# A block's output product, residual and norm on eight cores: the residual of one half under the product of the other, squares summed in groups

## The chip, the cores and the metric

One Trainium2 chip; the same program runs on its 8 cores at once (two dies of four cores). The metric is device time in microseconds of the slowest core; the median of the runs counts.

## What the reference computes

Two transformer blocks, one after the other, on one sequence of T = 1024 tokens with D = 1024 channels. Only the end of the first block's token mixer and the start of its feed-forward part matter here:

```python
mix = concat([y_a, y_b], -1) @ w_out           # output product, 1024 x 1024
h = x + rms_norm(mix, post_mix_g)              # first norm, residual
f = rms_norm(h, pre_ffn_g) @ w_up              # second norm, up product, 1024 x 5632
```

with `rms_norm(z, g) = z * rsqrt(mean(z * z) + eps) * g`, the mean over the 1024 channels.

## The kernel before

Channels lie on partitions: a tensor of 1024 channels is 8 column tiles (`KT = 8`) of 128 partitions by 1024 tokens. `HALVES` cuts the tokens into two halves of 512 (`HT`), called `b = 0, 1`.

An accurate product is made of three fp32r passes: operands are split into a high part (a rounded copy) and a low part (what is left), and hi x hi, hi x lo and lo x hi are summed in PSUM. Weights come in units of 512 KB. SyncE loads unit `n` into `w_raw[n % 2]` once unit `n - 2` is split (`w_ready`). GpSimd (`split`) makes the low part (L714) and, unless `n` is in `ACT_HIGHS`, the high part before it (L700); ScalarE makes the other high parts in `weight_high` (L2360). Either waits until TensorE has used unit `n - 2` (`w_used`). Each engine has its own instruction list in a fixed order, and a wait holds up all that is behind it.

The stretch around the change, in TensorE's order:

- the recurrence over 16 chunks of 64 tokens, its products on 64x64 tiles of the array (L858, L877, L891), filled up with the half of the output product whose input is `y_a`; those results go to DRAM (`o_scr`);
- the group norm of the tokens of `b = 1` (means and variances L991, L995), while the output product of `b = 0` runs;
- the output product for `y_b` (L1100): for each half 8 column tiles of 12 passes, a unit of weights for two tiles, `U_OUT1+8` to `+11` for `b = 0` and `+12` to `+15` for `b = 1`. VectorE adds each tile to what comes back from `o_scr` (`summed`, L1795), between the group norm's steps by `OUT_SUMS`; TensorE reuses a bank four tiles later;
- the first norm: ScalarE squares each sum (`half_square`, L2522), TensorE multiplies the square by a matrix of ones and sums over the tiles in PSUM (`half_sum`, L1087, a plain fp32 product of two records); ScalarE takes Ln and Exp (`half_root`, L2529, L2531). VectorE then scales (L1819), adds `x` (L1824, `h`), ScalarE makes the high part of `h` times the gain (`high`, L2537) and VectorE the low part (`low`, L1519). This is `half_residuals` on VectorE and `half_norms` on ScalarE;
- `first_units` (L1147): the first two units of the up product (`U_FFN1 = U_OUT1+16`, and `+17`), for `b = 0` and then `b = 1`, with the squares of `h` and their products of ones between them for the second norm, whose factor is applied after the product;
- the rest of the feed-forward part (L741, L1130): `U_FFN1+2` and on, up products and down products.

Two residual tiles of `b = 0` (`early = 2`) stand between VectorE's sums of `b = 1` (`added(1, m)`); the others come after the last sum. The last residual of the block (`q = 2`) uses the same functions with 5 such tiles. `x` is loaded again into `h` by `x_reload` (L660), 8 loads of 512 KB behind unit `U_OUT1+15`, once the group norm no longer uses the memory of `h`.

## Time and profile before

| | |
|---|---|
| runs | 1722.88, 1725.63, 1813.72 us; median 1725.63 |
| profiled execution | 1732.99 us, span of its slowest core (core 4) 1731.2 us |
| cores | spans 1719.0 to 1731.2 us, granted TensorE clock 0.986 to 0.993 |
| busy on core 4 | TensorE 97%, VectorE 60%, ScalarE 30%, GpSimd 23% |
| lines of this stretch | L1100 192 passes; L1087 128 records for all four norms; L1147 96 passes |

Times of rows count from the start of the span. In a row "x4" is the number of instructions merged. A pass's own duration includes its way through the array, so what it costs a busy TensorE is the distance to the next start. The granted clock is 1.00 at 2.4 GHz and 0.50 at 1.2 GHz.

### The profile page before, as it was taken

What the parts mean: (1) busy time and instruction counts of PE and PEld (TensorE: products, weight loads), DVE (VectorE), ACT (ScalarE), POOL (GpSimd) and SP (SyncE); (2) the same over time, 40 slices, a digit from 0 to 9 for tenths busy, and PEclk for the clock granted to TensorE, in tenths of its full rate; (3) what the DMA queues carried; (4) which work ended last, traced back from release to release, by engine and by line L of the source; (5) the groups of instructions that cost most, each with busy time, mean ns of one, the idle gap of its engine ahead of it and who ended that gap; (6) DMA issues with size and microseconds to landing.
All of it is one profiled execution on the core that took longest, in us unless ns stands there. A gap on an engine that the chain in (4) does not pass through costs nothing.

```text
span 1731.2 us, 24714 instructions; the slowest of 8 cores (1719.0 to 1731.2 us)
## 1 busy us (share of the span) xinstructions
PE 1678.3 (97%) x10684; PEld 1304.6 (75%) x10684; DVE 1043.0 (60%) x1114; ACT 520.7 (30%) x693; POOL 403.5 (23%) x162
## 2 busy tenths in 40 slices
PE   7999999998999999999999999999999999999997
PEld 5777788877776568888888888888886678666775
DVE  6566889633356687557557566566565842223787
ACT  5443311233344441111111111111113530043676
POOL 2444332222323412222222222222221064000000
PEclk9999999999999999999999999999999999999899
DMA  5122353544434401111111111111111011673992
GB/s 188 47 92 94 101 154 110 144 127 138 123 88 172 144 25 49 49 49 49 49 49 49 49 49 49 49 49 46 45 46 47 13 51 72 211 275 113 335 334 108
DMA packets 77084, 174.58 MB, mean 101 GB/s; under 512 B 26408, under 2 KB 32936, under 8 KB 76976
## 3 DMA queue, kind: packets, MB, share of 16 engines
q1 hardware_dynamic: 48496, 149.50, 26.8%
q10 hardware_dynamic: 28480, 23.50, 4.3%
q8 instruction: 85, 1.39, 0.3%
q14 instruction: 23, 0.19, 0.0%
HBM read 153.55 MB, written 19.40 MB: 100 GB/s over the span
## 4 chain that ended last, share of the span: by engine, by line
PE 89%; DVE 6%; issue 2%; ACT 2%; POOL 1%; DMA 0%; SPq 0%; DVEq 0%; ACTq 0%; POOLq 0%
PE ps L741 41%; PE ps L1130 13%; PE ps L1203 5%; PE ps L1415 4%; PE ps L1277 3%; PE ps L955 3%; PE ps L858 3%; PE ps L1087 2%; PE ps L1100 2%; PE ps L891 1%; PE ps L1291 1%; PE ps L798 1%; PE ps L1225 1%; DVE own_lo L1518 1%; PE ps L1330 1%
## 5 line engine op out<-in xcount | busy, mean ns | idle before, releaser
L714 POOL TENSOR_TENSOR w_lo<-w_raw,w_hi 128x1024 fp32r<-128x1024 f32 x117 | 293.9, 2512 | 703.0 <-ACT w_hi L2360 700.1
L741 PE MATMUL ps<-u_hi,w_hi 128*128 128x512 f32 x1072 | 336.6, 395 | 12.1 <-DVE w_lo L1518 9.7
L741 PE MATMUL ps<-u_lo,w_hi 128*128 128x512 f32 x1072 | 331.8, 391 | 0.0
L741 PE MATMUL ps<-u_hi,w_lo 128*128 128x512 f32 x1072 | 331.1, 390 | 0.0
L741 PEld LDWEIGHTS ps<-u_hi,w_hi 128*128 128x128 f32 x1072 | 200.9, 188 | 61.8 <-DVE w_lo L1518 10.1
L741 PEld LDWEIGHTS ps<-u_lo,w_hi 128*128 128x128 f32 x1072 | 202.3, 189 | 42.6
L741 PEld LDWEIGHTS ps<-u_hi,w_lo 128*128 128x128 f32 x1072 | 202.1, 188 | 42.5
L2360 ACT ACTIVATE w_hi<-w_raw 128x1024 fp32r<-128x1024 f32 x79 | 83.5, 1059 | 349.8 <-PE ps L741 238.6
L700 POOL TENSOR_TENSOR w_hi<-w_raw,cst 128x1024 fp32r<-128x1024 f32 x38 | 98.2, 2583 | 333.0 <-PE ps L741 141.7
L1887 DVE TENSOR_TENSOR o<-o,ps 128x1024 f32<-128x1024 f32 x72 | 87.5, 1216 | 44.2 <-PE ps L1130 43.7
L1130 PE MATMUL ps<-f_hi,w_hi 128*128 128x512 f32 x320 | 99.7, 393 | 0.2
L1130 PE MATMUL ps<-f_lo,w_hi 128*128 128x512 f32 x320 | 98.6, 389 | 0.0
L1130 PE MATMUL ps<-f_hi,w_lo 128*128 128x512 f32 x320 | 98.6, 389 | 0.0
L1518 DVE TENSOR_TENSOR own_lo<-ring,own_hi 128x1024 fp32r<-128x1024 f32 x71 | 83.6, 1221 | 16.6 <-ACT own_hi L2715 15.2
L1892 DVE TENSOR_TENSOR fpg<-ps,rs 128x1024 f32<-128x1024 f32 x22 | 27.0, 1225 | 100.7 <-PE ps L741 100.5
L2715 ACT ACTIVATE own_hi<-ring 128x1024 fp32r<-128x1024 f32 x71 | 72.9, 1057 | 17.4 <-PE ps L1415 17.3
L1896 DVE TENSOR_TENSOR fpu<-ps,rs 128x1024 f32<-128x1024 f32 x22 | 27.0, 1225 | 84.2 <-PE ps L741 84.2
L2575 ACT ACTIVATE f_hi<-sq 128x1024 fp32r<-128x1024 f32 x21 | 22.3, 1061 | 177.0 <-DVE sq L1938 177.0
L1130 PEld LDWEIGHTS ps<-f_hi,w_hi 128*128 128x128 f32 x320 | 59.3, 188 | 16.2 <-DVE o L1887 4.0
L1130 PEld LDWEIGHTS ps<-f_hi,w_lo 128*128 128x128 f32 x320 | 60.1, 188 | 12.6
L1130 PEld LDWEIGHTS ps<-f_lo,w_hi 128*128 128x128 f32 x320 | 60.1, 188 | 12.6
L1867 DVE TENSOR_SCALAR sums<-fpg,par 128x1024 f32<-128x1024 f32 x22 | 62.5, 2841 | 0.8
(360 smaller groups left out, 2869.9 us busy)
## 6 DMA issues: line engine op xcount, KB each, us to landing
w_raw<-weights SPq DMA_DIRECT2D x120, 512.0 KB, 3.5
ring<-own_weights SPq DMA_DIRECT2D x114, 512.0 KB, 8.6
x<-xT SPq DMA_DIRECT2D x8, 512.0 KB, 12.0
o_scr<-o_st ACTq DMA_DIRECT2D x16, 256.0 KB, 4.3
o<-o_scr SPq DMA_DIRECT2D x4, 1024.0 KB, 8.3
h<-xT SPq DMA_DIRECT2D x8, 512.0 KB, 10.5
bon_scr<-q ACTq DMA_DIRECT2D x4, 512.0 KB, 2.7
kap_scr<-k_st ACTq DMA_DIRECT2D x4, 512.0 KB, 2.7
```

Of the source, the lines that this page charges most:

```text
L700: return nc.gpsimd.tensor_tensor(dst, src, ones, ALU.mult)
L714: nc.gpsimd.tensor_tensor(lo[:], w_raw[s][:], hi[:].bitcast(F32), ALU.subtract).then_inc(w_ready, 1)
L741: ins = mm(acc[:, c], w[s][:, k, :], x[:, c], start=start and j == 0, stop=stop and j == 2)
L858: ins = mm(dst[half_of(hh ^ across), j, :], a(r, j), b(r, j), start=t == 0, stop=t == len(terms) - 1)
L1130: ins = mm(ps[2 + m % 2][:, c], w[u % 2][:, 4 * t + g, :], x[:, b, c], start=t + q == 0, stop=t == 1 and q == 2)
L1203: ins = mm(in2_tile(j)[:, c], w[:, k, :], x[:, k, c], start=k == 0 and q == 0, stop=k == KT - 1 and q == 2)
L1415: ins = mm(acc[:, c], x[:, k, :], w[:, c], start=first and k + j == 0, stop=last and k == KT - 1 and j == 2)
L1518: return V.tensor_tensor(dst, src, hi.bitcast(F32), ALU.subtract)
L1867: V.tensor_scalar(dst[:], src[:, 2:], par[:, bass.ds(tile_ + fc + 4 * NF1, 1)], par[:, bass.ds(tile_ + PAR["ffn_conv_b"], 1)], ALU.mult, A ...
L1887: V.tensor_tensor(o1[:, m, :], o1[:, m, :], ps[2 + m % 2][:], ALU.add).then_inc(*d_fa.inc(f"add{m}"))
L2360: A(weights_at(n)[0][:], w_raw[n % 2][:], ACT.Copy).then_inc(*a_wh.inc("hi"))
L2715: A(own_hi[split_place(n) % HB][:], ring[n % RING][:], ACT.Copy).then_inc(*a_wh.inc("hi"))
```

## The change

Three things change together.

1. The order of the residual. `EARLY` gives six tiles of `b = 0` in place of two between VectorE's sums of `b = 1`. The root of the first half (`half_root(0)`) comes after the second square of `b = 1`, in place of the third, and the first half's squares are moved on ScalarE between the group norm's high parts. `x` is reloaded in 16 halves: tiles 5 to 7 and the second reload of `o_scr` behind unit `+11`, the others behind units `+14` and `+15`.
2. The squares of both norms. `group_sums` multiplies four squares by 32 columns of ones each, at `tile_position=(0, 32 * j)`, so the sums of tiles j and j + 4 land on PSUM partitions 32j to 32j+31. After two groups ScalarE copies the bank with scale 1/32 to `group_sum` (`grouped`), and `whole_sum` adds the four sums by one product with the full matrix of ones. Four more tiles for squares are used.
3. High parts of units `+14` to `+17` are made by ScalarE in place of GpSimd.

```diff
-ROOT_AT = (2, 4)
+EARLY = (6, 5)
+
+SUMS_BEHIND = {(0, 7): [(0, 0)], (1, 0): [(0, 1)], (1, 1): [(0, 2)], (1, 4): [(1, 0)]}
-OUT1_HIGHS = range(U_OUT1 + KT + 2, U_OUT1 + KT + 6)
+OUT1_HIGHS = range(U_OUT1 + KT + 2, U_FFN1 + 2)
...
+        def square_index(q, b, m):
+            return 2 * KT + 2 * m + b if q == 1 else KT * (2 * q + b) + m
+        def square_slot(q, b, m):
+            i = square_index(q, b, m)
+            return half_tile[i % 4] if q > 1 or i % 8 < 4 else more_tile[i % 4]
+        def group_index(q, b, g):
+            return 4 + 2 * g + b if q else 2 * b + g
...
-                if k == KT + 4:
+                if k == KT + 3:
                     sums_reload(1)
+                    sp.wait_ge(*a_r.at(NCH - 1, "out", 1))
+                    sp.wait_ge(*d_r.at(NCH - 1, "s", 1))
+                    sp.wait_ge(*a_gt.at(2 * NP - 1, "ev"))
+                    for b in range(2):
+                        x_reload(range(5, KT), b)
+                if k == KT + 6:
+                    sp.wait_ge(*d_gl.at(2 * NP - 1, "lo"))
+                    x_reload(range(5), 0)
                 if k == KT + 7:
-                    x_reload()
+                    x_reload(range(5), 1)
...
+            def x_reload(tiles, b):
+                for m in tiles:
+                    if b:
+                        sp.wait_ge(x_ld[m], 32)
+                    sp.dma_start(h[:, m, HALVES[b]], x_in[m][:, HALVES[b]]).then_inc(x_ld[m], 16)
...
+            def group_sums(q, b, g):
+                if g == 0:
+                    pe.wait_ge(*((half_var, b + 1) if q else a_gl.at(2 * NP - 1, "ln")))
+                for j in range(4):
+                    m = 4 * g + j
+                    pe.wait_ge(half_sq, square_index(q, b, m) + 1)
+                    ins = mm(ps[3][32 * j:32 * j + 32, HALVES[b]], ptile("ones")[:, 0:32], square_slot(q, b, m), start=g == 0, stop=g == 1,
+                             tile_position=(0, 32 * j))
+                ins.then_inc(half_added, 1)
+            def whole_sum(q, b):
+                pe.wait_ge(half_grouped, 2 * q + b + 1)
+                mm(ps[3][:, HALVES[b]], ptile("ones"), group_sum[:], start=True, stop=True).then_inc(half_whole, 1)
...
                     ins.then_inc(*((w_used, 1) if m % 2 else p_o1.inc("m")))
-                    if b and m < NP:
-                        for k in (2 * m, 2 * m + 1):
-                            half_sum(0, 0, k)
-            for m in range(KT):
-                half_sum(0, 1, m)
+                    for c, g in SUMS_BEHIND.get((b, m), ()):
+                        if g == 2:
+                            whole_sum(0, c)
+                        else:
+                            group_sums(0, c, g)
...
-                            if j == 0:
-                                half_sum(q, b, k)
+                            if (b, j) == (0, 0) and k == 0:
+                                group_sums(0, 1, 1)
+                            if (b, j) == (0, 0) and k == 2:
+                                whole_sum(0, 1)
+                            if (b, j) == (1, 0) and k == 3:
+                                group_sums(1, 0, 0)
+                                group_sums(1, 1, 0)
+                            if (b, j) == (1, 1) and k == 0:
+                                group_sums(1, 0, 1)
+                                group_sums(1, 1, 1)
+                            if (b, j) == (1, 1) and k in (2, 4):
+                                whole_sum(1, k // 2 - 1)
...
+                if q < 2 and i > 7:
+                    act.wait_ge(half_added, (i - 8) // 4 + 1 if i < 24 else group_index(1, 1, 0) + 1)
...
+                def grouped(q, b):
+                    act.wait_ge(half_added, group_index(q, b, 1) + 1)
+                    if q or b:
+                        act.wait_ge(half_whole, 2 * q + b)
+                    A(group_sum[:], ps[3][:, HALVES[b]], ACT.Copy, scale=1.0 / 32).then_inc(half_grouped, 1)
+                weight_high(OUT1_HIGHS[0])
+                normed_hi(1, 0)
+                half_square(0, 0, 0)
+                weight_high(OUT1_HIGHS[1])
+                normed_hi(1, 1)
+                half_square(0, 0, 1)
+                for q in range(2):
+                    act.wait_ge(o_out[q], 16 * KT)
+                half_square(0, 0, 2)
+                weight_high(OUT1_HIGHS[2])
+                normed_hi(1, 2)
+                half_square(0, 0, 3)
+                half_square(0, 0, 4)
+                normed_hi(1, 3)
+                weight_high(OUT1_HIGHS[3])
+                for m in range(5, KT):
+                    half_square(0, 0, m)
+                half_square(0, 1, 0)
+                weight_high(OUT1_HIGHS[4])
+                grouped(0, 0)
+                half_square(0, 1, 1)
+                half_root(0, ps[3][:, HALVES[0]], HALVES[0], d_h1)
+                for m in range(2, KT):
+                    high(0, m - 2)
+                    half_square(0, 1, m)
+                    if m % 2 == 0 and m < 6:
+                        weight_high(OUT1_HIGHS[4 + m // 2])
+                grouped(0, 1)
+                high(0, KT - 2)
+                weight_high(OUT1_HIGHS[7])
+                half_root(1, ps[3][:, HALVES[1]], HALVES[1], d_h1)
+                high(0, KT - 1)
                 for m in range(KT):
                     high(1, m)
+                    half_square(1, 0, m)
+                    half_square(1, 1, m)
+                for b in range(2):
+                    grouped(1, b)
+                half_root(2, ps[3][:], slice(0, T), d_h1)
```

## Rows read from the trace of the kernel before

**Rows 1.** The page, section 4: shares of the chain that ended last

```profile
PE 89%; DVE 6%; issue 2%; ACT 2%; POOL 1%; DMA 0%; SPq 0%; DVEq 0%; ACTq 0%; POOLq 0%
```

**Rows 2.** The chain of waits, 528 to 640 us: start us, us, what

```profile
547.57 1.20 DVE o L1795 x2
...
551.98 1.05 ACT w_hi L2360
...
560.70 1.72 PE ps L1087 x4
...
582.06 2.40 DVE o L1819
...
606.11 0.68 DVE u_lo L1519
...
610.22 6.14 PE ps L1147 x27
...
628.16 1.13 ACT rs L2529
...
632.92 2.36 POOL w_lo L714
...
635.41 4.81 PE ps L741 x13
```

**Rows 3.** Windows of core 4: busy time by engine, granted clock, DMA share, GB/s

```profile
586.80:595.40 8.60, 6.58 (x17) 2.64 (x16) 8.39 (x8) 4.38 (x8) 5.21 (x2) 1.00 0.35 122
...
633.60:640.00 6.40, 4.59 (x13) 3.67 (x14) 6.29 (x5) 1.50 (x2) 1.67 (x1) 0.73 0.25 82
```

**Rows 4.** Timeline of PE: start us, us, what, [idle before <- releaser]

```profile
556.09 0.50 PE L1100 MATMUL ps<-m_hi,w_hi 128*128 128x512 f32 x1 [3.29 <-POOL w_lo L714]
...
557.14 0.63 PE L1100 MATMUL ps<-m_lo,w_hi 128*128 128x512 f32 x1
557.56 0.63 PE L1100 MATMUL ps<-m_hi,w_lo 128*128 128x512 f32 x1
...
594.82 0.70 PE L1087 MATMUL ps<-sums,cst 128*128 128x512 f32 x1 [2.02 <-ACT sums L2522]
```

**Rows 5.** Timeline of DVE in the residual

```profile
602.45 0.74 DVE L1819 SCALAR_TENSOR_TENSOR o<-o,par,rs 128x512 f32<-128x512 f32 x1
603.29 0.69 DVE L1824 TENSOR_TENSOR h<-h,o 128x512 f32<-128x512 f32 x1
603.90 0.74 DVE L1519 SCALAR_TENSOR_TENSOR u_lo<-h,par,u_hi 128x512 fp32r<-128x512 f32 x1
```

**Rows 6.** Timeline of ACT: half of a root, a high part of u2

```profile
576.62 0.63 ACT L2531 ACTIVATE rs<-rs 128x512 f32<-128x512 f32 x1
...
601.90 0.72 ACT L2537 ACTIVATE u_hi<-h,par 128x512 fp32r<-128x512 f32 x1 [0.87 <-DVE h L1824]
```

**Rows 7.** Timeline of PE in the recurrence: 64x64 tiles, and the switch to them

```profile
506.11 0.22 PE L891 MATMUL ps<-cst,bet 64*64 64x64 f32 x1
506.12 0.22 PE L858 MATMUL ps<-s_m,kap_r 64*64 64x64 f32 x1
...
506.17 0.22 PE L891 MATMUL ps<-cst,bet 64*64 64x64 f32 x1
...
514.37 0.40 PE L955 MATMUL ps<-ya_hi,w_lo 128*128 128x512 f32 x1
514.70 0.33 PE L858 MATMUL ps<-s_m,kap_r 64*64 64x64 f32 x4
```

**Rows 8.** Timeline of POOL and DVE beside each other

```profile
537.81 2.70 POOL L714 TENSOR_TENSOR w_lo<-w_raw,w_hi 128x1024 fp32r<-128x1024 f32 x1 [9.73 <-ACT w_hi L2360]
...
538.19 2.87 DVE L1518 TENSOR_TENSOR m_lo<-gn_t,m_hi 128x512 fp32r<-128x512 f32 x1
```

**Rows 9.** Timeline of SP, and the page's section 6

```profile
558.76 5.77 SPq L660 DMA_DIRECT2D h<-xT  x8
...
h<-xT SPq DMA_DIRECT2D x8, 512.0 KB, 10.5
```

More of the change, by code:

```diff
@@ L385, in build_program @@
         half_sq, half_added, half_var, half_rs = sem("half_squared"), sem("half_added"), sem("half_var"), sem("half_rs")
+        half_grouped, half_whole = sem("half_grouped"), sem("half_whole")
         half_tile = [t[:, c] for t in (sq, sums) for c in (slice(0, HT), slice(HT, T))]
+        more_tile = [at(f"square{j}", [P, HT], A4 + 16 + 2 * j)[:] for j in range(4)]
+        group_sum = at("group_sum", [P, HT], A4 + 24)
+        GROUPED = 2 * 2 * 2
+        def square_index(q, b, m):
[5 more added lines that the diff above has]
+            return 4 + 2 * g + b if q else 2 * b + g
         setup_done = sem("setup_done")
@@ L1131, in joint_down, with first_units @@
                     ins.then_inc(w_used if g == 3 else dn1, 1)
-            def first_units(n0, q, xh, xl, st_lo):
+            def first_units():
                 for b in range(2):
                     for j in range(2):
-                        n = n0 + j
+                        n = U_FFN1 + j
                         pe.wait_ge(w_ready, n + 1)
-                        if j:
-                            pe.wait_ge(half_var, b + 1 + (q - 1) // 2 * 3)
-                        elif b == 0 and q == 1:
-                            pe.wait_ge(*d_o1.at(2 * KT - 1, "add"))
+                        pe.wait_ge(*d_o1.at(KT + 4 + 2 * b + j, "add"))
                         for k in range(KT):
                             if j == 0:
-                                pe.wait_ge(*st_lo.at(KT * b + k, "lo"))
-                            for i, (w, x) in enumerate(((w_hi, xh), (w_hi, xl), (w_lo, xh))):
+                                pe.wait_ge(*d_h1l.at(KT * b + k, "lo"))
+                            for i, (w, x) in enumerate(((w_hi, u2_hi), (w_hi, u2_lo), (w_lo, u2_hi))):
                                 ins = mm(ps[j][:, HALVES[b]], w[n % 2][:, k, :], x[:, k, HALVES[b]], start=k + i == 0, stop=k == KT - 1 and i == 2)
@@ L2506, in _ @@
             factors(1, range(NP))
-            weight_high(OUT1_HIGHS[0])
-            normed_hi(1, 0)
-            normed_hi(1, 1)
-            weight_high(OUT1_HIGHS[1])
-            for i in (2, 3):
-                normed_hi(1, i)
-            for n in OUT1_HIGHS[2:]:
-                weight_high(n)
-            def half_square(q, b, m):
-                i = KT * (2 * q + b) + m
-                if i > 3:
-                    act.wait_ge(half_added, i - 3)
+            def half_square(q, b, m):
+                i = square_index(q, b, m)
+                if q > 1 and i > 4 * KT + 3:
+                    act.wait_ge(half_added, GROUPED + i - 4 * KT - 3)
+                if q < 2 and i > 7:
+                    act.wait_ge(half_added, (i - 8) // 4 + 1 if i < 24 else group_index(1, 1, 0) + 1)
                 if q % 2 == 0:
                     act.wait_ge(*(d_f_last if q else d_o1).at(KT * b + m, "add"))
-                A(half_tile[i % 4], (h if q % 2 else o1)[:, m, HALVES[b]], ACT.Square).then_inc(half_sq, 1)
+                A(square_slot(q, b, m), (h if q % 2 else o1)[:, m, HALVES[b]], ACT.Square).then_inc(half_sq, 1)
             def half_root(k, bank, c, st):
-                act.wait_ge(half_added, 4 * KT * (k // 3) + KT * (1, 2, 4)[k % 3])
+                if k > 2:
+                    act.wait_ge(half_added, GROUPED + KT * (1, 2, 4)[k - 3])
+                else:
+                    act.wait_ge(half_whole, (1, 2, 4)[k])
                 if k % 3 == 2:
@@ L2531, in half_root, with first_norms @@
                 A(rs[:, c], rs[:, c], ACT.Exp, scale=-0.5).then_inc(half_rs, 1)
-            def half_norms(q, bank, st, a_st, hi, gain):
+            def first_norms():
                 def high(b, m):
-                    act.wait_ge(*st.at(KT * b + m, "res"))
-                    A(hi[:, m, HALVES[b]], h[:, m, HALVES[b]], ACT.Copy, scale=pcol(gain, m)).then_inc(*a_st.inc("hi"))
-                k = 3 * q // 2
-                for m in range(KT):
-                    half_square(q, 0, m)
-                for m in range(KT):
-                    half_square(q, 1, m)
-                    if m == ROOT_AT[q // 2]:
-                        half_root(k, bank[0], HALVES[0], st)
-                    if m >= KT - 3 and m < KT - 1:
-                        high(0, m - KT + 3)
-                for m in range(KT):
-                    if m > 1:
-                        high(0, m)
-                    half_square(q + 1, 0, m)
-                    if m == 2:
-                        half_root(k + 1, bank[1], HALVES[1], st)
+                    act.wait_ge(*d_h1.at(KT * b + m, "res"))
+                    A(u2_hi[:, m, HALVES[b]], h[:, m, HALVES[b]], ACT.Copy, scale=pcol("pre_ffn_g", m)).then_inc(*a_h1.inc("hi"))
+                def grouped(q, b):
[35 more added lines that the diff above has]
+                high(0, KT - 1)
```

19 lines of the change are left out of this document (7 added, 12 removed).

## The prediction

> **What bounds the kernel now.** I read the cores and clock first (all eight within 12 us, table above), then the shares of the chain that ended last: TensorE carries 89% of it, VectorE 6% [rows 1]. So an edit pays only where that chain can be cut, and I went to the chain between the end of the recurrence and the second pair of up products [rows 2]. The reader is to see three stretches there. First TensorE with the output product; then, from 582.06 to 606.11 us, VectorE with the first half's residual; then TensorE again, where products of squares stand between the fp32r products, up to the root at 628.16, its Exp, the table load, unit U_FFN1+2's high and low parts, and the up product at 635.41. The windows show the same: ahead of the first up product TensorE is busy for 6.58 of 8.60 us, VectorE for 8.39 [rows 3]. TensorE stands still for 3.29 and 2.02 us [rows 4], and for 6.40 - 4.59 = 1.8 us before L741 [rows 3], and after the first of these it runs at the lower of its two clock levels: starts 0.42 us apart in place of 0.227 [rows 2, 4].
>
> The unit costs: an fp32r pass of 512 columns takes 6.14 / 27 = 0.227 us, so 12 passes (one column tile of the output product for one half) take 2.73 us, and 3 passes (one k of a first unit) 0.68. Two products of squares, four records, take 1.72, so one takes 0.86 [rows 2]. On VectorE one residual takes 603.90 - 602.45 = 1.45 us for its two operations and the low part 0.68 [rows 5]; one sum takes 1.20 / 2 = 0.60 [rows 2]. On ScalarE a copy or half of a root takes 0.63, a high part of u2 0.72 [rows 6], a weight's high part 1.05 [rows 2].
>
> **Products of squares.** 32 products of 0.86 = 27.5 us become 8 groups of four and 4 added products. If four column tiles run at once a group lasts as long as one product: 12 x 0.86 = 10.3 us, 17.2 less. The trace has no product 32 columns wide over 128 rows. The nearest rows are the recurrence's 64x64 tiles: records of L891 and L858, two of each, start within 0.01 us of 506.11 and the next four at 506.17, 0.06 us later, so four tiles, two column groups among them, do run at once [rows 7]. Bounds for a group: 0.86 (all together, also the least it can be), 1.72 (two at a time) and 3.44 (in turn). I take 0.86. Going from 128-wide to tiled products, the next start is 514.70 - 514.37 = 0.33 us later, 0.10 more than 0.227 [rows 7]; I charge one switch in and one out, 0.2 to 0.35, say 0.3, on each of 6 excursions (the four of the second norm go in pairs), 1.8 us in all. So TensorE has 17.2 - 1.8 = 15.4 us less to do. That is not the gain, because VectorE sets the pace of this stretch.
>
> The Trainium skill, TensorE: Matmul & The Clock Gate, Measured speedup vs the span model, gives 3.07x for four row tiles and 2.38x for three column tiles at 512 columns. By that a group would be an estimated 3.44 / 3.07 = 1.12 us, and the total below would grow by 0.26 x 16.2 / 2.58 = 1.6 us. No row here has such tiles.
>
> **Second half's start.** Unit U_OUT1+12 is late now: its high part runs at 551.98 behind the second half's group norm on ScalarE, and TensorE waits 3.29 us for the low part, to 556.09 [rows 2, 4]. In the new order the high part goes ahead of normed_hi(1, 2). It may start when unit +10 is used, two tiles before the first half's end: 552.80 - 2 x 2.73 = 547.3. High 548.4, low 551.0 (2.36 to 2.70 us on GpSimd [rows 2, 8]). But VectorE has seven passes of the group norm left, and an operation with two operands in SBUF stands behind a GpSimd split: L1518 took 2.87 us, where a pass of that kind takes 0.74 [rows 5], beside a split that ran 537.81 to 540.51 [rows 8]. So VectorE loses about 2.1 us. Its list after 547.57 (two sums 1.20, four norm steps 2.6, a low part, two sums, the last low part: 5.6 + 0.7) then ends at 547.57 + 6.3 + 2.1 = 555.9. TensorE runs the first group (0.86 + 0.3) from 552.8, starts the half at 554.0, waits at its last k for 555.9 and ends tile 0 at 556.6, where it ended at 560.70: 4.1 us earlier. If GpSimd's next split beats that last low part, it comes 2.4 us later.
>
> **Added waits.** The second group waits for the square of the last sum (557.3). Tile 1 ends near 561.2. Then TensorE itself waits at whole_sum(0, 0): ScalarE has weight_high(U_OUT1+14) ahead of the copy, and that needs the unit tile 1 has just finished: 1.05 + 0.63 + about 0.3 for the hand-overs, 2.0 us with the whole TensorE queue behind. Product 0.86, root 2 x 0.63 and its hand-overs: VectorE's first residual starts at 565.7, against 582.06.
>
> **Residual under the output product.** From 565.7 VectorE has 16 residuals (23.2), 16 low parts (10.9) and 6 sums (3.6): 37.7 us. The splits of units +15 and +16 fall into it: 2.1 each, 4.2. (Four high parts move from GpSimd to ScalarE, so half as many passes can collide; the split of unit +14 falls into VectorE's wait. On GpSimd only the next split stands behind the new waits for ScalarE.) Each tile costs VectorE 1.45 + 0.68 + 0.60 = 2.73, as much as TensorE, so it falls behind by the collisions, and the last sum lands near 586. TensorE has started its first up product at 582.0, does one k and waits 4 us for the last square. That is longer than the 3.29 after which the clock fell, so I charge a fall: it lasted some 3.5 us (557.14 to 560.70 [rows 2, 4]) and gives half, about 1.6 us to the second root. Last square 586.6, group 587.9, two k 1.4, whole sum 0.9, clock 1.6, root and last high part with hand-overs 2.5: the first half's last low part may start at 594.3. VectorE has by then done 8 residuals, 7 low parts and 6 sums, 20.0 us, and 4.2 of collisions, and is free at 589.9: it waits 4.4. In the second half ScalarE's squares of tile 4 wait for TensorE's pair of groups behind k = 3, and high parts stand behind them: 1.3, and 0.9 for the last high part. Sum: 565.7 + 37.7 + 4.2 + 4.4 + 2.2 = 614.2 for the last low part. Behind it on TensorE: k = 7 0.7, one k 0.7, two groups 2.0, two k 1.4, a whole sum 0.9, two k 1.4, a whole sum 0.9, hand-over 0.2: root at 622.4, where it was at 628.16 [rows 2]. The squares' tail is longer than now, where every product of squares stands right behind its k.
>
> From the root on nothing changes: Exp, table, high, low, up product at 635.41 [rows 2], each 5.8 us earlier. TensorE's shorter list does not help, it waits there 5 us for that low part in place of 1.8.
>
> **Queue of loads.** The x loads become 16 halves. Now eight issues take 5.77 us and land 10.5 us after issue [rows 9], so 16 issues take up to 11.5. Tiles 5 to 7 and the second reload go on SyncE's queue ahead of unit +12's load, behind unit +11's; the second halves wait 10.5 us for the landing of the first, an estimate of 541 for the last issue, when unit +12's load is due anyway (its pace is unit +10's low part, ending 540.51 [rows 8]). Cost 0 to 1 us, hidden as long as it lands by 547.3. The reload no longer competes with it. The rest goes behind unit +14's load, needed at 570 or later. I take nothing; if unit +12 were 3 us late, the 4.1 us above would be down to about 1.
>
> **Total.** -5.8 us. The profiled execution took 1732.99 us, so it becomes 1727.2; the median of the three runs was 1725.63, 7.4 lower, so 1719.8. The second norm keeps its split of five tiles and its single products; only offsets change there, at no cost.
>
> **Rivals.** (a) The tiles run in turn: 2.58 us more a group. Four groups lie fully on the chain (10.3), the first has 0.7 us of slack (1.9), the pair behind k = 3 has 1.2 (4.0): 16.2 more, net +10.4, 1736.0, slower. It decides from 0.86 + 5.8 / 16.2 x 2.58 = 1.8 us a group. Against it speak the 64x64 rows [rows 7]; for it, that they have 64 rows each, not 128. Chance 0.07. (b) Two at a time: 5.4 more, 1725.2, no change. Chance 0.09. (c) Late high parts: the low part beaten by a split (2.4) and another fall of the clock at the 2.0 us wait (1.8, since the wait of 2.02 us left the clock at 1.00 and the one of 1.8 stands in a window at 0.73 [rows 3, 4]): 1724.0. Chance 0.2. (d) Collisions and clock cost nothing (4.2 and 1.6), and 1.4 of VectorE's wait for the root goes too: 1712.6. For it, splits that fall into waits cost nothing; against it, VectorE lost the race before [rows 8]. Chance 0.16. The forecast keeps 0.48. That the change does not do what it says would show as (a) too: the products are fewer only if they overlap.
>
> **Range.** (b), (c) and (d) belong in it, (a) mostly not. Low end: (d) less 1.4 us, half of what lies between the runs of 1722.88 and 1725.63: 1711. High end: (b) and (c) partly together, 1725.2 + 4, hence 1729. About 2% (34 us) is what a measurement here can tell from no change; only a case that no row shows gets there, so 0.01 on either side and 0.98 within.
>
> **What would show it.** In the new trace: records of a group starting within 0.01 us, their second ones 0.43 later; the second half's first tile ended near 556.6; TensorE waiting about 2 us for ScalarE's copy after tile 1; the first residual at 565.7; the last sum near 586 with TensorE waiting 4 us; the root near 622.4; TensorE idle about 5 us before L741's successor. It is wrong if group records follow each other by 0.43, if the first residual starts past 569, or if VectorE's list from there takes much more or less than 48.5 us.

## The result, and the profile after

The changed kernel takes 1717.68 us (median of 7 runs, 1716.51 to 1721.46), the kernel before 1725.63 (1722.73 to 1920.17). The ratio is 0.9967, 95% interval 0.9955 to 0.9979: a gain of 0.2 to 0.45%, or 3.6 to 7.8 us. Forecast: 1719.8, range 1711 to 1729. Ratios leave out executions in which one die ran at a lower clock, so they are used below and not single medians; all are to the kernel before. The profiled execution took 1721.46 us; its core 3 (span 1719.6) is shown unless another is named.

The page's shares of the chain are almost those of before: TensorE gave up 2% and no other engine took the end over [rows 1].

```profile
PE 87%; DVE 6%; issue 2%; ACT 2%; POOL 1%; DMA 1%; SPq 0%; DVEq 0%; ACTq 0%; POOLq 0%
```

The chain of waits over the stretch of [rows 2] (start us, us, what):

```profile
557.29 1.70 DVE m_lo L1571
559.03 0.96 PE ps L1146 x3
559.99 1.34 PE ps L1126 x8
...
565.99 1.14 PE ps L1133 x2
567.16 0.70 ACT rs L2579
568.54 0.76 DVE o L1872
...
589.09 1.05 PE ps L1126 x2
590.14 1.60 PE ps L1190 x6
591.74 0.87 PE ps L1133 x2
592.63 0.70 ACT rs L2579
...
606.41 1.90 PE ps L1126 x16
608.33 1.15 ACT sq L2569 x2
610.13 0.75 DVE u_lo L1572
...
613.06 3.91 PE ps L1190 x9
...
623.55 1.12 ACT rs L2579
...
628.30 2.35 POOL w_lo L743
630.78 9.29 PE ps L770 x27
```

The reader is to see a new shape: groups (L1126), whole sums (L1133) and roots (L2579) stand between VectorE's pieces, where before one block of VectorE from 582.06 to 606.11 stood ahead of the up products. At 608.33 ScalarE's squares wait for groups and VectorE's low part waits for ScalarE: a hand-over in a circle of three engines. Nine passes from 613.06 take 3.91 us, where 9 x 0.227 = 2.04 would do: TensorE's clock has fallen there.

Absolute times of two executions can't be subtracted, as the cores come to the second output product at different times. So I set each core's marks against its first pass (530.45 us on the core shown before, 532.33 here), and take the median over eight cores. The roots are the starts of `half_root(0)`, `(1)` and `(2)` on ScalarE. The last column ends at the first pass of unit U_IN2, the next transformer block's first product ("the third block's first product" in an expectation below); it holds the rest of the feed-forward part:

| us from the output product's first pass | first residual | root 1 | root 2 | root 3 | first pass of unit U_FFN1+2 | from there to the first pass of unit U_IN2 |
|---|---|---|---|---|---|---|
| before | 51.60 | 45.44 | 66.38 | 97.68 | 104.93 | 714.63 |
| after | 34.88 | 33.49 | 58.96 | 90.26 | 97.49 | 716.82 |
| one tile for all | 39.58 | 38.19 | 65.42 | 106.54 | 113.77 | 716.64 |
| wide products, in blocks | 37.63 | 36.27 | 60.54 | 98.30 | 105.54 | 716.14 |
| wide products, scattered | 37.63 | 36.27 | 60.54 | 90.35 | 97.60 | 714.58 |
| residual late | 46.35 | 33.52 | 59.40 | 97.72 | 104.95 | 716.50 |
| before, unit +12 first | 47.70 | 41.54 | 62.49 | 93.80 | 101.05 | 716.21 |
| copy first | 33.60 | 32.23 | 57.40 | 88.93 | 96.16 | 716.33 |
| high parts on GpSimd | 33.51 | 32.14 | 71.48 | 102.78 | 110.01 | 716.58 |
| next high part early | 34.97 | 33.58 | 59.05 | 90.45 | 95.26 | 716.05 |
| all three edits | 33.60 | 32.23 | 57.33 | 87.85 | 92.67 | 715.44 |
| load first | 33.58 | 32.21 | 57.31 | 88.21 | 93.03 | 716.14 |
| half norm early | 33.71 | 32.33 | 57.43 | 84.59 | 89.41 | 715.34 |
| both of these | 33.59 | 32.22 | 57.34 | 84.47 | 89.28 | 714.64 |

So the changed stretch gained 104.93 - 97.49 = 7.4 us, and the stretch behind it gave 2.2 back: net 5.2, inside the interval. From unit U_IN2 to the end the execution shown for before took 378.6 us (median of its cores) and the thirteen others 370.4 to 372.5, the kernel before with one swap among them (372.3); that difference belongs to one execution and not to the change. Where the 2.2 went stands in the up product (windows: length, busy time by engine, clock, DMA share, GB/s; then TensorE's timeline):

```profile
584.60:595.50 10.90, 9.05 (x32) 4.42 (x30) 8.51 (x14) 6.57 (x10) 2.41 (x1) 1.00 0.09 38
628.38:634.78 6.40, 4.00 (x10) 3.16 (x11) 6.33 (x4) 0.92 (x1) 2.25 (x1) 0.64 0.29 82
```

```profile
630.78 1.19 PE L770 MATMUL ps<-u_hi,w_hi 128*128 128x512 f32 x2 [5.21 <-POOL w_lo L743]
631.77 1.05 PE L770 MATMUL ps<-u_lo,w_hi 128*128 128x512 f32 x2
632.62 1.05 PE L770 MATMUL ps<-u_hi,w_lo 128*128 128x512 f32 x2
...
636.04 1.05 PE L770 MATMUL ps<-u_hi,w_hi 128*128 128x512 f32 x2
```

The forecast 5 us of waiting are 5.21, but the same window that granted 0.73 before [rows 3] grants 0.64: two passes take 0.85 where two at the higher clock take 0.46, for some 6 us. Before, the wait was 1.8 us, and on six cores of eight the clock did not fall. Count TensorE's records longer than 0.55 us in this whole stretch (3098 records and 3.2 to 3.4 us of idle time on every core of all fourteen kernels): a core with 38 takes 714.4 to 714.7 us, with 44 to 46 it takes 715.8 to 716.3, with 51 or 52 it takes 717.2 to 717.4. So the clock accounts for it. Before has 38 on six cores; after has 44 to 52 on all eight.

The groups in the new trace, and the two waits of TensorE that were forecast:

```profile
554.31 0.39 PE L1146 MATMUL ps<-m_hi,w_lo 128*128 128x512 f32 x1
554.63 0.62 PE L1126 MATMUL ps<-sq,cst 128*32 128x512 f32 x2
554.64 0.62 PE L1126 MATMUL ps<-sums,cst 128*32 128x512 f32 x2
555.09 0.60 PE L1126 MATMUL ps<-sq,cst 128*32 128x512 f32 x2
555.10 0.60 PE L1126 MATMUL ps<-sums,cst 128*32 128x512 f32 x2
555.63 0.50 PE L1146 MATMUL ps<-m_hi,w_hi 128*128 128x512 f32 x1
...
565.99 1.13 PE L1133 MATMUL ps<-group_sum,cst 128*128 128x512 f32 x2 [1.69 <-ACT group_sum L2594]
...
589.09 1.05 PE L1126 MATMUL ps<-square,cst 128*32 128x512 f32 x2 [1.67 <-ACT square L2569]
```

Eight records start in two bunches 0.45 us apart. From the last pass ahead to the first behind it is 1.32 us; less the usual 0.227 that is 1.09, or 0.86 + 0.23. Where two groups stand together it is 606.01 to 608.20, 1.96 = 2 x 0.86 + 0.24. So four tiles cost one product and a switch in and out about 0.24. The Trainium skill, TensorE: Matmul & The Clock Gate, Measured speedup vs the span model, has 2.38x for three column tiles and 3.07x for four row tiles; here four column tiles of 32 give 4 x 0.86 / 0.86 = 4.0x between neighbours in one mode, and 3.44 / 1.09 = 3.2x with the switches. The page's tiles are not these, so the measurement here decides.

### The profile page after: what moved, and what is told of

It reads as the page before. It is cut to its first block, busy times and chain, and to the rows that moved or that the text cites. A ratio compares the mean times of both kernels' runs of the same rounds, so it can differ in the third digit from the quotient of the medians.

```text
span 1719.6 us, 24743 instructions; the slowest of 8 cores (1706.0 to 1719.6 us)
## 1 busy us (share of the span) xinstructions
PE 1656.8 (96%) x10692; PEld 1288.0 (75%) x10692; DVE 1042.1 (61%) x1114; ACT 526.5 (31%) x701; POOL 395.5 (23%) x158
## 4 chain that ended last, share of the span: by engine, by line
PE 87%; DVE 6%; issue 2%; ACT 2%; POOL 1%; DMA 1%; SPq 0%; DVEq 0%; ACTq 0%; POOLq 0%
PE ps L770 42%; PE ps L1176 13%; PE ps L1256 4%; PE ps L1468 4%; PE ps L984 3%; PE ps L1330 3%; PE ps L887 3%; PE ps L1117 1%; PE ps L920 1%; PE ps L827 1%; PE ps L1344 1%; PE ps L1278 1%; DVE own_lo L1571 1%; PE ps L1002 1%; DVE o L1872 1%
## 5 line engine op out<-in xcount | busy, mean ns | idle before, releaser
L770 PEld LDWEIGHTS ps<-u_hi,w_hi 128*128 128x128 f32 x1072 | 201.4, 189 | 66.7 <-issue 12.5
L2413 ACT ACTIVATE w_hi<-w_raw 128x1024 fp32r<-128x1024 f32 x83 | 87.9, 1059 | 357.7 <-PE ps L770 217.6
L729 POOL TENSOR_TENSOR w_hi<-w_raw,cst 128x1024 fp32r<-128x1024 f32 x34 | 88.5, 2602 | 317.8 <-PE ps L770 143.1
L1926 DVE SCALAR_TENSOR_TENSOR sums<-fpg,par,sums 128x1024 f32<-128x1024 f32 x44 | 62.6, 1422 | 1.6
```

Of the source, the lines that this page charges most:

```text
L729: return nc.gpsimd.tensor_tensor(dst, src, ones, ALU.mult)
L770: ins = mm(acc[:, c], w[s][:, k, :], x[:, c], start=start and j == 0, stop=stop and j == 2)
L1926: V.scalar_tensor_tensor(out=dst[:], in0=src[:, q:T + q], scalar=par[:, bass.ds(tile_ + fc + 2 * NF1 * q, 1)], in1=dst[:], op0=ALU.mult, o ...
L2413: A(weights_at(n)[0][:], w_raw[n % 2][:], ACT.Copy).then_inc(*a_wh.inc("hi"))
```

## The experiments

Theory 1 is the prediction's: VectorE's list and the hand-overs between engines set the pace, and TensorE's saved products show only where it is the late one. Theory 2 is that TensorE's own work sets the pace. Diffs are cut to the core.

**One tile for all** (the groups' products go in turn through column tile 0):

```diff
-    ins = mm(ps[3][32 * j:32 * j + 32, HALVES[b]], ptile("ones")[:, 0:32], square_slot(q, b, m), start=g == 0, stop=g == 1, tile_position=(0, 32 * j))
+    ins = mm(ps[3][0:32, HALVES[b]], ptile("ones")[:, 0:32], square_slot(q, b, m), start=m == 0, stop=m == KT - 1, tile_position=(0, 0))
```

> The changed kernel with all four products of a group on one column tile (columns 0 to 31), so that they can only run in turn; the sums land on the wrong partitions, so this kernel leaves the right factors out. Stage times are from the first pass of the second output product; in the changed kernel the first residual comes at +34.9, the three roots at +33.5, +59.0, +90.1 and the up product of unit U_FFN1+2 at +97.5 us (median of the cores). Theory 1 (VectorE's list and the waits around it set the pace): eight groups cost 2.58 us more each, but only part of it lies on the chain: up product at +110 to +114. Theory 2 (TensorE's own work sets the pace): all 20.6 us show: +118. If the four tiles did not run side by side in the changed kernel anyway: +97.5.

Measured: 1.0049 (1.0017 to 1.0081), 113.77 us, 16.3 more than the changed kernel; rival (a) had 16.2, and this is within theory 1's 110 to 114. The three roots come 4.7, 6.5 and 16.3 us later than in the changed kernel; rival (a)'s terms, put where the groups stand, give 4.5, 7.1 and 16.2, so its parts held to 0.6 us and not only its sum. A product of 32 columns alone takes as long as one of 128 (four records of L1126 in 1.74):

```profile
551.22 1.90 PE L1126 MATMUL ps<-sq,cst 128*32 128x512 f32 x4
552.96 0.59 PE L1126 MATMUL ps<-sums,cst 128*32 128x512 f32 x1
```

**Wide products, in blocks** (products of 128 columns at the places of the groups, no copies, no whole sums):

```diff
-    ins = mm(ps[3][32 * j:32 * j + 32, HALVES[b]], ptile("ones")[:, 0:32], square_slot(q, b, m), ..., tile_position=(0, 32 * j))
+    ins = mm(ps[3][:, HALVES[b]], ptile("ones"), square_slot(q, b, m), start=m == 0, stop=m == KT - 1)
```

> The changed kernel, new order kept, but with the squares' products 128 columns wide again, each group four products in turn, no copy and no added product. TensorE has 32 x 0.86 = 27.5 us of them in place of 12 us. Theory 1: groups are dearer (+2.3 us each) but the copies, the added products and the 2 us wait at the first of them go: up product at +101 to +104, against +97.5. Theory 2: all 15.4 us come back: +113. First residual: theory 1 +35 to +37, since its root stands behind a weight's high part anyway.

Measured: 0.9986 (0.9948 to 1.0024), 105.54 us: above theory 1, below theory 2. Eight wide products in one block (core 2, TensorE 602.01 to 609.0) hold the slots of the squares, and ScalarE waits for them:

```profile
609.08 1.15 ACT L2564 ACTIVATE sq<-h 128x512 f32<-128x512 f32 x2 [7.83 <-PE ps L1126]
```

Behind it a low part is late, and TensorE in turn waits 1.95 us for it at 611.68. ScalarE's wait at this place is 2.85 us in the changed kernel. Of the 8.1 us more than the changed kernel 1.6 stand ahead of root 2 and 6.5 behind it. Whether those 6.5 are the price of wide products or of their block, this run does not tell; the scattered run below was made for that.

**Residual late** (the changed kernel with groups and copies, but the first half's residual behind the sixth tile, as before):

```diff
-EARLY = (6, 5)
+EARLY = (2, 5)
...
-                    high(0, m - 2)
+                    if m > 5:
+                        high(0, m - 6)
```

> The changed kernel with two residual tiles between the sums of the second half in place of six; groups, reloads and weight high parts stay. Theory 1: VectorE starts its 16 residuals only when the second half's output product is nearly through, so the first one comes some 10 us later than +34.9, but it meets fewer GpSimd splits and its waits shrink: up product at +100 to +103. Theory 2: TensorE is the bound, the place of the residual does not matter: +97.5.

Measured: 0.9994 (0.9959 to 1.0029), 104.95 us. Both theories miss: with groups and unit +12 early but the residual late, nothing is left of the gain. Root 2 is 7.0 us sooner than before, but from there to root 3 it takes 38.3 us, where the kernel before and the changed one take 31.3: what VectorE did not do under the output product it does behind root 2. That is not all: between these two roots TensorE is at the lower clock for 6.8 to 17.1 us (granted clock 0.78 to 0.91 by core), where the changed kernel has 3.4 to 6.8 us (0.89 to 0.95) and before none on seven cores of eight. The core with 6.8 us takes 37.0 from root to root, the three with 17.1 take 39.1 to 39.4. By that slope, 0.22 us for each us at the lower clock, the median core's 12.6 us are an estimated 2.7 of the 7.0 lost there.

**Before, unit +12 first** (the kernel before, one swap on ScalarE's queue):

```diff
             weight_high(OUT1_HIGHS[1])
+            weight_high(OUT1_HIGHS[2])
             for i in (2, 3):
                 normed_hi(1, i)
-            for n in OUT1_HIGHS[2:]:
+            for n in OUT1_HIGHS[3:]:
```

> The kernel before with one swap: ScalarE makes the high part of unit U_OUT1+12 ahead of the last two high parts of the group norm. Stages before: first residual +51.6, roots +45.4, +66.4, +97.7, up product +104.9. Theory 1: TensorE's wait of 3.3 us and the clock's fall behind it go, at a price of about 2 us on VectorE, which then ends the last low part of the second half late: everything from tile 0 of the second half comes 3 to 4 us earlier, up product at +101 to +102. Rival: the wait is only moved to the low part of the group norm and given back at VectorE's last sum: +104 to +105.

Measured: 0.9981 (0.9943 to 1.002), 101.05 us: -3.9, of the forecast 4.1. TensorE's wait of 3.29 us at the second half's first pass [rows 4] is gone; what is left is one of 0.83 us for VectorE's low part, at the last k of that half's first tile. The fall of the clock behind the old wait is gone with it: before, the one core on which it did not happen (core 5) comes to the up product at 103.40, 1.5 us ahead of the median. So an estimated 1.5 of the 3.9 are the clock. Of the gain 1.6 us are given back, as the clock now falls at the up product on all eight cores (716.21), and the interval of the whole time holds 1.

**Copy first** (the first copy of sums ahead of unit +14's high part):

```diff
-                weight_high(OUT1_HIGHS[4])
                 grouped(0, 0)
+                weight_high(OUT1_HIGHS[4])
```

> The changed kernel with one swap on ScalarE: the copy of the first half's group sums ahead of the high part of unit U_OUT1+14. TensorE's 1.7 us wait at the first added product should go, and with it the clock's risk. Theory 1 (VectorE's list from the first residual on sets the end): first root +31.6 in place of +33.5, first residual +33.0, up product of unit U_FFN1+2 at +95.6 to +96.2 in place of +97.5. Rival (TensorE's own work and the waits at the end set it): the third root moves by less than 0.5, up product at +97.

Measured: 0.9976 (0.9943 to 1.0008), 96.16 us, 1.3 better than the changed kernel; TensorE's wait of 1.69 us at the whole sum was real and on the path, and theory 1 had 95.6 to 96.2. The interval of the whole time holds 1 and does not tell this version from the changed kernel; the stages do.

**High parts on GpSimd** (units U_OUT1+14 to +17 back from ScalarE to GpSimd):

```diff
-OUT1_HIGHS = range(U_OUT1 + KT + 2, U_FFN1 + 2)
+OUT1_HIGHS = range(U_OUT1 + KT + 2, U_OUT1 + KT + 6)
```

> The changed kernel with the high parts of units +14 to +17 on GpSimd again (2.4 us each there, ahead of the low part). Theory 1: GpSimd's passes beside VectorE's residuals double, two to three more waits of about 2 us, less the 1 us that the weight's high part no longer stands ahead of the copy: up product at +99 to +101. Rival (who makes the high part does not matter, ScalarE and GpSimd are both idle enough): +97.5.

Measured: 1.0059 (1.0019 to 1.0098), 110.01 us, 12.5 more than the changed kernel: far beyond the expectation. The first residual is 1.4 sooner, but root 2 comes 12.5 later. The timelines of GpSimd and VectorE on core 0 show why:

```profile
570.52 2.40 POOL L729 TENSOR_TENSOR w_hi<-w_raw,cst 128x1024 fp32r<-128x1024 f32 x1 [8.28 <-PE ps L1146]
573.00 2.72 POOL L743 TENSOR_TENSOR w_lo<-w_raw,w_hi 128x1024 fp32r<-128x1024 f32 x1
575.97 2.52 POOL L729 TENSOR_TENSOR w_hi<-w_raw,cst 128x1024 fp32r<-128x1024 f32 x1 [0.26 <-PE ps L1146]
```

```profile
571.09 2.38 DVE L1872 SCALAR_TENSOR_TENSOR o<-o,par,rs 128x512 f32<-128x512 f32 x1
573.57 2.70 DVE L1877 TENSOR_TENSOR h<-h,o 128x512 f32<-128x512 f32 x1
576.19 2.85 DVE L1572 SCALAR_TENSOR_TENSOR u_lo<-h,par,u_hi 128x512 fp32r<-128x512 f32 x1
```

Each of these passes of GpSimd catches one VectorE operation that takes 0.7 us elsewhere and here ends about half a microsecond behind the pass, some 2 us late. Of eight GpSimd passes on this core between 550 and 582 us seven catch one (2.2 to 2.9 us long) and the first falls into a wait of VectorE; the changed kernel has two such operations. The Trainium skill, SBUF — State Buffer, Who interferes with whom, has the rule: a VectorE instruction with two inputs in SBUF contends with a GpSimd instruction that reads SBUF, and the one that issues second blocks. These rows agree.

The collisions are not the whole price. Low parts and squares come late, TensorE waits 4.19 us for a square at 564.84 and twice about 3 us behind it (core 0), and between roots 1 and 2 it is at the lower clock for 10.2 to 17.1 us on every core (granted 0.79 to 0.87), where the changed kernel has none. Cores with 10.2 us take 38.4 from root to root, those with 17.1 take 39.7 to 40.0: by that slope the clock is an estimated 3 us of the 12.5. Moving four high parts to ScalarE, which the prediction took as a remark in brackets, is thus a condition of the whole change.

**Next high part early** (U_FFN1+2's high part ahead of the second norm's copies):

```diff
+                weight_high(U_FFN1 + 2)
                 for b in range(2):
                     grouped(1, b)
```

> The changed kernel with the high part of unit U_FFN1+2 ahead of the last two copies on ScalarE, in place of behind the second norm's root and the table load. TensorE then waits only until VectorE has read the first bank: up product at +95.1 (2.4 us earlier). The wait before it falls from 5.2 to 2.8 us, so the clock stays down for a shorter time or not at all: the way from there to the third block's first product, now 716.8 us in the median core, becomes 715 to 716. If the clock's level does not hang on that wait, it stays at 716.8.

Measured: 0.9941 (0.9913 to 0.997), 95.26 us, 2.2 better than the changed kernel and as forecast. The stretch behind is 716.05, at the edge of its 715 to 716: with a wait of 2.8 us in place of 5.2 the clock still falls on seven cores of eight, but none has more than 46 slow records.

**All three edits** (the two above, and the whole sums behind k = 1 and 3 in place of 2 and 4):

> The changed kernel with the copy ahead of unit +14's high part, the high part of unit U_FFN1+2 ahead of the last copies, and the second norm's two added products one k earlier each (behind k = 1 and k = 3). Theory 1: 1.8 us from the first, 2.4 from the second, 0.9 from the third: up product at +92.2 to +93 in place of +97.5, and one us less behind it. Total 5 to 6 us below the changed kernel, ratio to the kernel before 0.993 to 0.995. If what is won is given back: 0.9967 as the changed kernel.

Measured: 0.9929 (0.9903 to 0.9954), 92.67 us, for a forecast 92.2 to 93. TensorE's wait ahead of the up product is now for VectorE's product out of PSUM (core 7), and 2.11 us long where it was 5.21; four cores of eight keep the clock:

```profile
621.72 0.73 PE L770 MATMUL ps<-u_hi,w_hi 128*128 128x512 f32 x2 [2.11 <-DVE fpg L1945]
```

**Wide products, scattered** (wide products as above, but the second norm's one pair behind each k of unit (b=1, j=0)):

```diff
-                            if (b, j) == (1, 0) and k == 3:
-                                group_sums(1, 0, 0)
-                                group_sums(1, 1, 0)
...
+                            if (b, j) == (1, 0):
+                                for c in range(2):
+                                    one_sum(c, k)
```

> The changed kernel without groups: both norms' sums by 128-wide products, as in the kernel before, those of the second norm one pair behind each of the eight weight products k of unit (b=1, j=0), and not four pairs at once as in the wide-products run. Theory 1 (the groups save only TensorE time, some 3.5 us, and what the wide-products run lost beyond that was the place where its products stood): the way from the second output product to the first product of unit U_FFN1 + 2 is about 101 us, the time near that of the changed kernel plus 3 us (1720 to 1722). Theory 2 (128-wide fp32 products hold up the low parts wherever they stand, so that the groups are what makes the early residual pay): the way stays at 105 us or more, the time at 1725 or above.

Measured: 0.9959 (0.9942 to 0.9977), 97.60 us. Both theories miss, and to the same side: without a single group the kernel is as fast as the changed one. Core 4, TensorE, ScalarE and a window:

```profile
603.38 0.80 PE L1197 MATMUL ps<-u_hi,w_hi 128*128 128x512 f32 x1
604.01 0.39 PE L1197 MATMUL ps<-u_lo,w_hi 128*128 128x512 f32 x1
604.24 0.39 PE L1197 MATMUL ps<-u_hi,w_lo 128*128 128x512 f32 x1
604.48 1.88 PE L1135 MATMUL ps<-square,cst 128*128 128x512 f32 x4
605.79 0.79 PE L1197 MATMUL ps<-u_hi,w_hi 128*128 128x512 f32 x1
```

```profile
608.30 0.72 ACT L2587 ACTIVATE u_hi<-h,par 128x512 fp32r<-128x512 f32 x1 [0.36 <-DVE h L1877]
...
618.44 1.12 ACT L2579 ACTIVATE rs<-ps,par 128x1024 f32<-128x1024 f32 x1 [8.38 <-PE ps L1135]
```

```profile
602.00:618.44 16.44, 16.44 (x48) 8.90 (x48) 7.37 (x11) 6.99 (x12) 0.00 (x0) 1.00 0.00 0
```

Three passes and a pair of sums come in a beat of 2.41 us, VectorE's beat is 2.12. Neither ScalarE nor VectorE waits for a slot, and TensorE, busy for all 16.44 us of 602.00 to 618.44 at a clock of 1.00, ends as early as the groups' tail does with its copies, whole sums and waits (root 3 at 90.35 against 90.26). The clock does not fall between the roots on any core. From root 2 to root 3 it takes 29.8 us; the changed kernel's eight cores take 30.7 to 32.2, but groups take only 29.9 on the three cores (core 6 of copy first, cores 3 and 4 of next high part early) on which the clock holds there. TensorE's wait ahead of the up product is 1.8 us on all cores, as before, and six of eight keep the clock: 714.58 in the stretch behind, where the groups have 716.82. Roots 1 and 2 are those of the run in blocks, so the second norm's sums in blocks, which free their slots four at a time and not one by one, cost 105.54 - 97.60 = 7.9 us, all behind root 2.

**Load first, half norm early, both** (on top of all three edits). The first issues the reload of x for tiles 5 to 7 behind unit +12's load; the second takes the second norm's squares and groups of the first half during the units ahead, so that one group, copy and whole sum stay in the tail:

```diff
-                if k == KT + 3:
-                    (x_reload of tiles 5 to 7)
+                if k == KT + 4:
+                    (x_reload of tiles 5 to 7)
```

```diff
+                            if (b, j) == (0, 1) and k == 4:
+                                group_sums(1, 0, 0)
+                            if (b, j) == (1, 0) and k == 1:
+                                group_sums(1, 0, 1)
+                            if (b, j) == (1, 0) and k == 5:
+                                whole_sum(1, 0)
+                                group_sums(1, 1, 0)
```

> The version with all three small edits (92.67 us from the second output product to the first product of unit U_FFN1 + 2), with the reload of x for tiles 5 to 7 issued behind the load of unit U_OUT1 + 12 instead of ahead of it. Theory 1 (that load lands some 5 us later than in the kernel before because the reload holds the queue, and the high part that waits for it carries the rest along): the high part of unit U_OUT1 + 12 starts about 2 us sooner, the first residual 1 to 2 us sooner than 33.6 us, the whole way 91 to 92 us, ratio to before 0.992. Rival (VectorE's list sets the first residual anyway, and what is saved is waited out at the next whole sum): the way stays within 0.5 us of 92.67.

> The version with all three small edits (92.67 us), with the second norm's squares of its first half, their two groups and the copy taken ahead, during the units of halves b = 0 and (0, 1), so that behind the last low part only one group, one copy and one whole product are left. Theory 1 (the tail behind the last squares is a chain of groups, copies, whole sums and logarithm on ScalarE and TensorE in turn, and each link taken out shortens it by its own length): third root some 3 us sooner (about 84.8 us in place of 87.85), the way about 89.6 us, ratio to before 0.990 to 0.992. Rival (the squares taken ahead push ScalarE's high parts of the units back, and TensorE waits for them): the way stays at 92.7 us or grows.

> The edits of the two runs before it together: the load of unit U_OUT1 + 12 ahead of the reload of x, and the first half of the second norm's sums taken ahead. Theory 1: the two gains lie in different stages and add, so the way from the second output product to the first product of unit U_FFN1 + 2 is 88 to 89 us and the ratio to before 0.989 to 0.991. Rival: no more than the better of the two alone.

Measured: 0.9941 (0.9921 to 0.996) and 93.03 us; 0.9916 (0.9901 to 0.9931) and 89.41 us; 0.9911 (0.9896 to 0.9926) and 89.28 us. The load's rival held: in the changed kernel unit +12's high part waits for TensorE to release the unit on five cores and for the load on three, and on core 7 it starts 17.0 us from the first pass with either order. Where the reload goes first the load can be late on single cores: the first residual is over 1 us behind the rest on nine cores of 80 in the ten kernels with that order (three of them in next high part early, none in four of the kernels), and on none of the 16 cores of the two runs that load first. That is what one would look for, but 16 cores are too few to show it. The half norm behaved as expected: root 3 at 84.59 for a forecast 84.8, and 89.41 for 89.6. Both together miss their 88 to 89: 89.28, no more than the better of the two alone, which was the rival. Its tail (core 7 of both together) has one copy with a 1.26 us wait where the changed kernel has two, of 3.58 and 2.73:

```profile
606.18 0.60 ACT L2598 ACTIVATE group_sum<-ps 128x512 f32<-128x512 f32 x1 [1.26 <-PE ps L1127]
```

Half norm early, with or without the load, is the fastest version run, 0.8 to 0.9% under the kernel before. Its interval overlaps that of all three edits, so the order of these two rests on the stages (89.41 against 92.67).

## Why the prediction was right, and where it was not

The total and the direction were right, the cause in part. In its own steps:

- **Products of squares.** 0.86 for a group held, the switch is 0.24 for 0.3 charged. In turn, rival (a), they cost 16.3 more (16.2).
- **Unit +12 ahead.** 4.1 forecast, 3.9 by itself. The second half's first tile ends 26.2 us from the first pass; the forecast's 556.6 is 26.15.
- **Added wait at whole_sum(0, 0).** 2.0 forecast, 1.69 measured and worth 1.3. First residual forecast 35.25 us from the first pass, measured 34.88.
- **Residual under the output product.** Two collisions of 2.0 each came as forecast:

```profile
574.17 2.70 DVE L1877 TENSOR_TENSOR h<-h,o 128x512 f32<-128x512 f32 x1
...
580.77 2.77 DVE L1872 SCALAR_TENSOR_TENSOR o<-o,par,rs 128x512 f32<-128x512 f32 x1
...
587.63 0.68 DVE L1848 TENSOR_TENSOR o<-o,ps 128x512 f32<-128x512 f32 x1
...
594.64 0.82 DVE L1572 SCALAR_TENSOR_TENSOR u_lo<-h,par,u_hi 128x512 fp32r<-128x512 f32 x1 [2.08 <-ACT u_hi L2587]
```

The last sum came at 55.3 us from the first pass, forecast 55.5. That is core 3; the median core is at 54.0. Then the step failed that charged a fall of the clock: TensorE did one k, as forecast, but the products of the last group went one by one as their squares came, so that the 4 us fell into pieces, the longest 1.67 us, and the window granted 1.00. So the 1.6 us were not due, VectorE waited 2.08 for the last high part in place of 4.4, and root 2 stood at 58.96 (60.30 on core 3) where the steps give 61.4. Of these 2.4 us 0.4 were there at the first residual, 1.2 at the last sum and 0.8 came behind it.
- **Second half.** Forecast 91.95 - 61.4 = 30.6 us from root 2 to root 3, measured 31.3 (30.7 to 32.2 by core). The slot waits that it named are in the rows (VectorE 1.16 and 0.44 us for ScalarE, 2.2 forecast in all). Not in the forecast is the clock: behind root 2 it falls on all eight cores, for 3.4 us on five and 6.8 on three, and the nine slow passes from 613.06 are on the chain. So the fall charged ahead of root 2 came behind it, and cost 0.8 to 2.3 us by core, against the 29.9 of cores without one. The window of core 3:

```profile
603.66:625.78 22.12, 17.82 (x78) 9.85 (x76) 8.52 (x13) 10.95 (x19) 0.00 (x0) 0.92 0.00 0
```

- **From the root on nothing changes.** Root 3 to the up product is 7.23 us, before 7.25. But "TensorE's shorter list does not help, it waits there 5 us" left out what the wait does behind it. A second fall that nothing in the sum stands for: 2.2 us.
- **Queue of loads, nothing.** True to 0.3 us on seven cores of eight. On core 3, the one profiled, unit +12's load was issued 13.4 us from the first pass (10.1 in the trace of before), behind the x loads, ScalarE waited for it, and the first residual was 1.3 us behind the median core's:

```profile
532.42 13.30 SPq L689 DMA_DIRECT2D h<-xT  x6
545.77 10.13 SPq L572 DMA_DIRECT2D w_raw<-weights  x3
```

```profile
551.46 1.06 ACT L2413 ACTIVATE w_hi<-w_raw 128x1024 fp32r<-128x1024 f32 x1 [4.92 <-DMA w_raw<-weights]
```

The sum was -5.8 us: 7.4 were won in the stretch (1.6 more: root 2 was 2.4 early, the way from there to root 3 0.7 longer) and 2.2 were lost behind it. Errors of opposite sign hid each other; that the total came within 0.6 us was in part luck.

What the experiments add is what the prediction never split. Of the 7.4 us, 3.9 are the swap on ScalarE's queue, by itself, and some 1.5 of these the clock. The other 3.5 come from the early residual together with an order of sums that does not block: groups do it, and scattered wide products do it as well (97.60). Groups with a late residual lose 3.9 against the swap alone (104.95 against 101.05), the early residual with sums in blocks loses 4.5 (105.54). I thought of 15.4 us less on TensorE as a saving that VectorE's pace hides; the scattered run shows that it buys 1.6 us up to root 2 (58.96 against 60.54), which the fall of the clock behind root 2 takes back, and where the clock holds there groups are no faster (29.9 against 29.8). The longer wait ahead of the up product, 5.21 us for 1.8, comes on top. Why groups with a late residual are slower than the kernel before with its swap was not tried; from first residual to root 3 it takes 51.4 us where the kernel with the swap takes 46.1. Its rows show a wait of ScalarE for slots of 3.15 us and the lower clock of which an estimated 2.7 us come; the rest stays open. Why the clock falls on two cores of eight before and on all eight with the swap, with the same 1.83 us wait, stays open.

## What to carry to other kernels

Price a saved operation by the engine that waits, and not by the one that executes it: first try the same order with the old operations spread one by one, for a block of operations that holds buffers can cost far more than the same operations one by one (7.9 us here). Make one run for each edit that has a sum of its own, since here a swap of one line was over half of the gain of the stretch. A longer idle stretch ahead of a long run of products has a price behind it: look at the granted clock in the window after the wait, not only at the wait. Look at it in every run that is compared: a variant that makes TensorE wait more can lose to its waits and once more to the clock.

## What the runs showed of the hardware that was not expected

- Four column tiles of 128x32, 512 columns of fp32, run fully together: four products in 0.86 us. One alone takes 0.87, and a change from 128-wide passes and back costs 0.24.
- A GpSimd pass of 2.4 to 2.8 us costs VectorE about 2 us when it catches an operation that reads two operands of SBUF (seven passes of eight on the core shown). Four more passes among the residuals brought five more such operations there; with the waits and the clock behind them they were 12.5 us.
- After a wait of 5.2 us ahead of the up product the clock fell on all 40 cores of the five kernels that have it (44 to 52 slow records where a core without a fall has 38). After waits of 1.8 to 2.8 us it fell on 40 cores of 72, never to more than 46 records: on 12 of 24 at 1.8 us, 16 of 32 at 2.1, 5 of 8 at 2.5 and 7 of 8 at 2.8. Each core's time for the next 714 us follows the number of slow records, 0.2 us each.
- Between roots 2 and 3 the granted clock was 1.00 on all eight cores of the scattered run, 0.89 to 0.95 in the changed kernel and 0.78 to 0.91 with the residual late, where TensorE waits for squares and low parts.
